# A hybrid decoder trunk: prompt probabilities turned in blocks of 32 by VectorE, their products with the values on 32-row tiles, and the decays computed ahead of the scores

## The chip, the core and the metric

The kernel runs on one core of one Trainium2 chip. The time is the device time of one execution in microseconds; several executions are timed and the median counts. The kernel before takes 1083.68 us, the median of 3 runs from 1083.01 to 1084.06 us.

## What is computed

One inference step of a decoder trunk of 2 layers at width 1024, in float32, for 256 prompt tokens and 8 samples of 4 new tokens each: 288 token columns in all. Each layer is

```python
xn = rmsnorm(x, norm1_g); z = xn @ w_in + b_in        # 4368 columns, split over four branches
log_a = log_sigmoid(a_lr @ w_alpha2 + b_alpha) / 16   # branch A: decays of gated linear attention
q_in, k_neg = q * exp(bcum), k * exp(-bcum)           # bcum: running sum of log_a in chunks of 64
k_last = k * exp(b_last - bcum)                       # o = tril(q_in k_neg') v + q_in S
o_d = softmax(qd kd' / 8, band of 128, sinks) @ vd    # branch D: 8 query heads, 2 kv heads of 64
x = x + (sum_b sigmoid(xn W_gate_b + b_gate_b) * (o_b W_branch_b)) @ W_out
x = x + SwiGLU(rmsnorm(x, norm2_g))
```

Branch B is a gMLP spatial gate, branch C a causal depthwise convolution of width 31 with a layer norm. In branch D a prompt query sees the 128 keys up to its own: the first 128 queries read one block of 128 keys (8 heads, 128 x 128 probabilities each), the next 128 queries read two (8 heads, 128 x 256). The outputs are the new activations and the new states and caches.

## The kernel before, in words

Activations lie with features on partitions and the 288 tokens in the free dimension. Weights come as blocks of 128 x 1024 float32 through a ring of four slots: SP loads a block into `raw` (`load`, L338 to L343), ScalarE (ACT) rounds it to `w_hi` (`split`, L917 to L923), GpSimd (POOL) or VectorE (DVE) subtracts to `w_lo` (L1781, L1289), and TensorE (PE) runs three passes for each 128 x 128 unit, L443, L444 and L448, with 288 columns each. A layer has 34 blocks of `w_in` (Z), 32 of the gates, 16 of the branches, 8 of `w_out`, 44 of gate/up and 24 of down. The result of a block lies in one of two (later four) PSUM banks until ACT or DVE drains it.

Everything else of a layer, the mixers, is threaded between the blocks. On PE and ACT a generator `mixers` is advanced once after every block, and runs on to the first step whose number in the table `STEP` is above the block just done; a step with a smaller number than the one ahead of it follows at once. So `probs_s_turned=35` makes one long visit behind block 35: the samples' transposes (L547, L549), the prompt's (L554, L563), the samples' product with values (L572, L578), the prompt's (L587, L591), `decay_in` (L599), and the transposes of branch A's values (L458, L610). On DVE the order is fixed by `CONV_RUNS`: so many of the convolution's steps (two instructions on bank 7 each, L1372), then the next piece of `mixers`, and again. DVE's instructions in that stretch are not tied to blocks but to semaphores alone.

For the prompt's attention PE writes scores into banks 2 to 5 (L519, L541), DVE scales and masks them and takes maxima, ACT takes exponentials with row sums (L1013), and DVE divides (`softmax_out`, L1417 to L1422). Then PE turns the probabilities, 24 transposes of 128 x 128 into PSUM, ACT copies them out in three copies of 1024 columns (L1026, L1028, L1030), and PE multiplies by the values `vt` (tokens on partitions) in six products of 512 columns with 64 outputs each:

```python
pe.matmul(ps[r, 4, :], vt[:, 0, r], prob0_t[:, 512 * kvh:512 * kvh + 512], start=True, stop=True)
...
mm = pe.matmul(ps[r, 5, :], vt[:, a, r], prob1_t[:, a, 512 * kvh:512 * kvh + 512],
               start=a == 0, stop=a == 1)
```

The decays come after that: PE's `decay_in` (L599) into banks 2 and 3, ACT's bias, Abs, Exp and Ln (L1048 to L1053), DVE's minimum, subtraction, two scans, a copy and four subtractions (L1481 to L1494), ACT's three exponentials (L1060 to L1063), DVE's products (L1500 to L1506), and PE's `att_in` (L623) behind block 41. `chunks` (L648) follows behind block 43, and three state steps (L670) behind blocks 44 to 46.

A float32 product appears in the trace as two records for each instruction of the program; a transpose and the three block passes as one.

Of the kernel before, what the change touches and what calls it, by code (L numbers as in the profile page):

```python
# [27 lines left out]
P = 128  # L28
TS = DEC_B * DEC_T
# [58 lines left out]
for _name, _n in (("eps6", 1), ("eps5", 1), ("heads", TS), ("of_head", P), ("ident", P), ("upper", P), ("band", 2 * P),  # L88
# [10 lines left out]
    chunk1=44, chunk2=45, chunk3=46, gla_spread=53, n1_sums=0, n1_rstd=0, n1_sums0=3, n1_rstd0=3, c_gate0=12,  # L99
    lr_sums=8, c_gate=8, qk_sq=14, qk_sums=14, qk_rstd=3, qk_turned=15, scores0=25, tok_copied=27, scores1=9,  # L100
    exp0=20, exp1=25, probs_turned=21, probs_copied=31, prompt_pv=26, prompt_od=25, smp_scores=27, conv0=35,
    conv1=48, exp_s=33, probs_s_turned=35, probs_s_copied=32, smp_pv=26, smp_od=36, decay_in=24, decay_log=22,
    v_copied=40, decay_exp=35, att_in=41, k_copied=43, gelu=46, chunks=43, smp_old=33, old_out=44, smp_out=47,
# [3 lines left out]
    in1=66, in2=66, in3=73, v_turn=3, k_turn=42, probs1_turned=0)  # L107

CONV_RUNS = (8, 1, 0, 2, 5, 2, 0, 2, 4, 1, 12, 3, 4, 3, 1, 4, 6, 5, 2, 4, 9, 10, 8, 9, 10, 7, 3, 8, 2, 0, 3, 5,
             2, 0, 5, 1, 0, 11, 2, 4, 2, 3, 6, 5, 0, 6, 7, 4, 13, 0, 11, 13, 7, 3)  # L110
# [30 lines left out]
def trunk_program(nc, dram):  # L141
# [3 lines left out]
    with ctx:  # L145
# [71 lines left out]
        prob0_t = prob_t[:, 0:1024]  # L217
        prob1_t = prob_t[:, 1024:3072].rearrange("p (a n) -> p a n", a=2)
# [5 lines left out]
        bcum, e_pos, k_neg, e_last = gl[:, 0], gl[:, 1], gl[:, 2], gl[:, 3]  # L224
# [109 lines left out]
        def _(sp):  # L334
# [44 lines left out]
            for l in range(DEPTH):  # L379
                g0 = l * BLOCKS  # L380
                for b in range(NZ):
# [4 lines left out]
                    if b in (24, 30):  # L386
# [49 lines left out]
        def _(pe):  # L436
# [33 lines left out]
            def mixers(l, l1):  # L470
# [29 lines left out]
                yield from at("qk_turned")  # L500
                pe.wait_ge(E("qk_rstd"), l1)
# [8 lines left out]
                pe.wait_ge(E("qk_done"), l1)  # L510
                for k in range(2):
                    pe.transpose(ps[:, 6, k * P:(k + 1) * P], z[:, D_V, k * P:(k + 1) * P], c("ident"))
# [38 lines left out]
                yield from at("probs_turned")  # L551
                pe.wait_ge(E("probs0"), l1)
                for h in range(8):
                    mm = pe.transpose(ps[:, 2 + h // 4, (h % 4) * P:(h % 4 + 1) * P], prob0[:, h, :], c("ident"))  # L554
                mm.then_inc(E("probs0_turned"), 1)
                yield from at("probs1_turned")
                pe.wait_ge(E("probs1"), l1)
                for a in range(2):
                    if a:
                        pe.wait_ge(E("probs0_copied"), l1)  # L560
                    for h in range(8):
                        kvh, j = h // 2 % 2, 2 * (h // 4) + h % 2
                        mm = pe.transpose(ps[:, 4 - 2 * a + kvh, j * P:(j + 1) * P],  # L563
                                          prob1[:, h, a * P:(a + 1) * P], c("ident"))
                    mm.then_inc(E("probs1_turned"), 1)
# [17 lines left out]
                pe.wait_ge(E("probs1_copied"), l1)  # L583
                pe.wait_ge(E("tok_copied"), l1)
                for kvh in range(2):
                    r = slice(64 * kvh, 64 * kvh + 64)
                    pe.matmul(ps[r, 4, :], vt[:, 0, r], prob0_t[:, 512 * kvh:512 * kvh + 512], start=True, stop=True)  # L587
                for a in range(2):
                    for kvh in range(2):
                        r = slice(64 * kvh, 64 * kvh + 64)  # L590
                        mm = pe.matmul(ps[r, 5, :], vt[:, a, r], prob1_t[:, a, 512 * kvh:512 * kvh + 512],  # L591
                                       start=a == 0, stop=a == 1)
# [1365 lines left out]
```

## Time and profile before

| | before |
|---|---|
| median of 3 runs | 1083.68 us (1083.01 to 1084.06) |
| the profiled execution's own time | 1083.58 us |
| its span | 1081.8 us |
| PE busy | 1076.5 us, 100% |
| PE weight loads busy | 1055.2 us, 98% |
| DVE busy | 706.8 us, 65% |
| ACT busy | 591.7 us, 55% |
| POOL busy | 451.9 us, 42% |
| share of PE in the chain that ended last | 98% |

The span runs from the first to the last instruction of the profiled execution; 1.8 us of its own time lie around the span. The timeline view merges neighbouring records of one line: the first column is the start of the first, the second the time from there to the end of the last, and "x8" their count. Matmuls overlap, so that the step from one start to the next tells what a group costs, and not its length.

### The profile page before, as it was taken

The page shows a single profiled execution, that of the slowest core. Times are in us where ns is not written, and L with a number is a line of the kernel's source. Part 1 is how long each engine was busy: PE and PEld are TensorE (multiplying, and loading weights), DVE is VectorE, ACT ScalarE, POOL GpSimd, SP SyncE. Part 2 cuts the span into 40 slices and gives each one's busy share as a digit, 9 for nine tenths or more (in the row PEclk, how much of TensorE's full clock was granted, in tenths as well). Part 3 has the DMA queues.
Part 4 walks back from the last instruction along what each step waited for, and adds up shares of the span by engine and source line. Part 5 has one row for each costly group of instructions (what it writes and reads, how often), then busy time and mean ns, then how long its engine had stood idle before and what let it go on. Part 6 is the DMA issues. An engine that isn't in the chain of part 4 may idle for free.

```text
span 1081.8 us, 20569 instructions
## 1 busy us (share of the span) xinstructions
PE 1076.5 (100%) x8587; PEld 1055.2 (98%) x8587; DVE 706.8 (65%) x1019; ACT 591.7 (55%) x900; POOL 451.9 (42%) x251
## 2 busy tenths in 40 slices
PE   9999999999999999999999999999999999999999
PEld 8999989999999999999999998999999999999998
DVE  7698689565775555555549856795567765555543
ACT  6555674777455444444446456657765464444431
POOL 2777655673732111101177866657737221111000
PEclk9999999999999999999999999999999999999999
DMA  8755444444556766555554544434554655555552
GB/s 262 283 176 168 143 146 128 128 148 155 175 170 197 204 205 191 169 164 171 178 149 157 169 161 152 149 119 144 150 157 153 224 166 173 158 167 163 180 172 83
DMA packets 62492, 181.46 MB, mean 168 GB/s; under 512 B 16544, under 2 KB 19232, under 8 KB 61728
## 3 DMA queue, kind: packets, MB, share of 16 engines
q1 hardware_dynamic: 61392, 176.07, 52.3%
q10 hardware_dynamic: 1008, 4.08, 1.0%
q8 instruction: 68, 1.11, 0.4%
q14 instruction: 24, 0.20, 0.1%
HBM read 174.90 MB, written 7.27 MB: 168 GB/s over the span
## 4 chain that ended last, share of the span: by engine, by line
PE 98%; DMA 1%; ACT 0%; POOL 0%; DVE 0%; SPq 0%; issue 0%; POOLq 0%
PE ps L443 31%; PE ps L448 30%; PE ps L444 30%; DMA x<-in_x 1%; PE ps L463 0%; PE ps L648 0%; PE ps L541 0%; PE ps L765 0%; PE ps L591 0%; PE ps L458 0%; PE ps L670 0%; PE ps L599 0%; PE ps L736 0%; PE ps L486 0%; PE ps L563 0%; PE ps L519 0%
## 5 line engine op out<-in xcount | busy, mean ns | idle before, releaser
L443 PE MATMUL ps<-x_hi,w_hi 128*128 128x288 f32 x1952 | 583.0, 299 | 1.1 <-POOL x_lo L1776 0.5
L444 PE MATMUL ps<-x_lo,w_hi 128*128 128x288 f32 x1952 | 575.8, 295 | 0.0
L448 PE MATMUL ps<-x_hi,w_lo 128*128 128x288 f32 x1952 | 574.0, 294 | 0.0
L923 ACT ACTIVATE w_hi<-raw 128x1024 fp32r<-128x1024 f32 x314 | 325.8, 1051 | 144.3 <-PE ps L448 126.7
L1781 POOL TENSOR_TENSOR w_lo<-raw,w_hi 128x1024 fp32r<-128x1024 f32 x129 | 331.7, 2583 | 160.7 <-ACT w_hi L923 160.3
L443 PEld LDWEIGHTS ps<-x_hi,w_hi 128*128 128x128 f32 x1952 | 365.7, 187 | 7.7 <-issue 4.5
L448 PEld LDWEIGHTS ps<-x_hi,w_lo 128*128 128x128 f32 x1952 | 367.5, 188 | 0.0
L444 PEld LDWEIGHTS ps<-x_lo,w_hi 128*128 128x128 f32 x1952 | 366.5, 188 | 0.3
L1289 DVE TENSOR_TENSOR w_lo<-raw,w_hi 128x1024 fp32r<-128x1024 f32 x185 | 232.5, 1258 | 118.8 <-ACT w_hi L923 118.8
L1805 POOL TENSOR_TENSOR work<-work,rs 128x288 f32<-128x288 f32 x44 | 35.7, 810 | 237.5 <-ACT work L1250 237.5
L448 PE MATMUL ps<-h_hi,w_lo 128*128 128x288 f32 x352 | 104.4, 296 | 0.0
L443 PE MATMUL ps<-h_hi,w_hi 128*128 128x288 f32 x352 | 104.0, 296 | 0.0
L444 PE MATMUL ps<-h_lo,w_hi 128*128 128x288 f32 x352 | 102.6, 292 | 0.0
L1372 DVE SCALAR_TENSOR_TENSOR ps<-hist_p,prm,ps 128x256 f32<-128x256 f32 x240 | 96.8, 482 | 0.3
L1250 ACT ACTIVATE work<-work 128x288 f32<-128x288 f32 x44 | 19.6, 445 | 107.8 <-DVE work L1736 107.7
L1800 POOL TENSOR_TENSOR zg<-zg 128x288 f32<-128x288 f32 x48 | 53.3, 1132 | 48.5 <-DVE zg L1696 48.4
L928 ACT ACTIVATE zg<-ps,prm 128x288 f32<-128x288 f32 x52 | 25.9, 498 | 79.7 <-PE ps L448 79.7
L1766 POOL TENSOR_TENSOR work<-work 128x288 f32<-128x288 f32 x21 | 25.6, 1217 | 100.8 <-ACT work L1157 100.8
L444 PEld LDWEIGHTS ps<-h_lo,w_hi 128*128 128x128 f32 x352 | 67.1, 191 | 0.0
L443 PEld LDWEIGHTS ps<-h_hi,w_hi 128*128 128x128 f32 x352 | 66.1, 188 | 0.0
L448 PEld LDWEIGHTS ps<-h_hi,w_lo 128*128 128x128 f32 x352 | 66.0, 187 | 0.0
L934 ACT ACTIVATE zg<-ps,prm 128x288 f32<-128x288 f32 x64 | 31.7, 495 | 57.3 <-PE ps L448 57.1
(262 smaller groups left out, 1055.2 us busy)
## 6 DMA issues: line engine op xcount, KB each, us to landing
raw<-in_w_up SPq DMA_DIRECT2D x88, 512.0 KB, 4.1
raw<-in_w_z SPq DMA_DIRECT2D x66, 512.0 KB, 3.6
raw<-in_w_gate SPq DMA_DIRECT2D x64, 512.0 KB, 3.6
raw<-in_w_branch SPq DMA_DIRECT2D x32, 512.0 KB, 3.6
raw<-in_w_down SPq DMA_DIRECT2D x32, 512.0 KB, 3.7
raw<-in_w_out SPq DMA_DIRECT2D x16, 512.0 KB, 3.6
raw<-in_w_down SPq DMA_DIRECT2D x16, 384.0 KB, 3.2
kv<-in_state ACTq DMA_DIRECT2D x2, 1024.0 KB, 5.2
```

Of the source, the lines that this page charges most:

```text
L443: pe.matmul(out, wh, rh, start=start, stop=False)
L444: pe.matmul(out, wh, rl, start=False, stop=False)
L448: return pe.matmul(out, w_lo[:, slot, u * UNIT:(u + 1) * UNIT], rh, start=False, stop=stop)
L923: act.activation(w_hi[:, slot, :], raw[:, slot, :], ACT.Copy).then_inc(hi_done, 1)
L928: ins = act.activation(z[:, t, :], ps[:, t % 2, 0:T], ACT.Identity, bias=p("b_in", t))
L934: act.activation(gate[:, t, :], ps[:, t % 2, 0:T], ACT.Identity, bias=p("b_gate", t)).then_inc(bank_free[t % 2], 1)
L1289: dve.tensor_tensor(w_lo[:, slot, :], raw[:, slot, :], w_hi[:, slot, :].bitcast(f32), ALU.subtract)\
L1372: ins = dve.scalar_tensor_tensor(out=acc, in0=src, scalar=w, in1=acc, op0=ALU.mult, op1=ALU.add)
L1766: pool.tensor_tensor(sq[:, 0, :], sq[:, 0, :], sq[:, k, :], ALU.add).then_inc(squares, 1)
L1781: pool.tensor_tensor(w_lo[:, slot, :], raw[:, slot, :], w_hi[:, slot, :].bitcast(f32), ALU.subtract).then_inc(lo_pool, 1)
L1800: pool.tensor_tensor(gate[:, d, :], gate[:, d, :], gate[:, t, :], ALU.add).then_inc(summed, 1)
L1805: pool.tensor_tensor(gate_s[:, k % 2, :], gate_s[:, k % 2, :], rs[:, :], ALU.mult).then_inc(gate_ready, 1)
```

## The change

Four things, all in the mixers.

1. The prompt's probabilities are no longer turned by PE. DVE turns them, each block of 32 x 32 by itself, from the first half of `work` to the second, one instruction for the first query block (1024 columns) and one for the second (2048 columns). ACT's three copies go.
2. The product with the values runs on tiles of 32 rows. The values are laid out anew by 16 small DMAs a layer on SP's queue, from `vt` to `v_rows`, which lies in gate tiles that are free then; SP waits for `tok_copied` ahead of them, and they stand ahead of the loads of gate blocks 0 and 1. PE's row tile q (partitions 32q to 32q+31) takes the queries 32q to 32q+31 of both query blocks, writes to bank 2+q, and adds up over the key blocks of 32 inside the band: q+1 for the first query block and 5 for the second, for two kv heads (column tiles of 64). The turns go round over the four row tiles. The product moves from behind block 35 to behind block 36.
3. The decays are computed ahead of the scores: `decay_in` on PE moves into the visit behind block 15, into banks 6 and 7 (conv's first step on bank 7 now waits for `decay_y`), ACT's part to blocks 16 and 17, DVE's to between the rotary part and the scores, with the minimum and the subtraction in one instruction and without the copy; `decays` and `to_last` lie in gate tiles. ACT's three exponentials stay at block 35.
4. The steps behind move: `probs_s_turned` to 32, `exp_s` to 29, the prompt's second exponentials to 31, `v_turn` and `att_in` to 38, `k_turn` to 40, `chunks` to 41, the state steps to 42 to 44; `CONV_RUNS` is another table. The transposes of branch A's values write to banks 2 and 3 in place of 4 and 5, and the wait for `v_copied` moves from `att_in` to `k_turn`.

```diff
-    exp0=20, exp1=25, probs_turned=21, probs_copied=31, prompt_pv=26, prompt_od=25, smp_scores=27, conv0=35,
+    exp0=20, exp1=31, prompt_pv=36, prompt_od=37, smp_scores=27, conv0=36,
...
+        v_rows = zg[:, NZ + 4 * KC - 4:NZ + 4 * KC, :].rearrange("p a t -> p (a t)")[:, 0:1024]\
+            .rearrange("p (c n) -> p c n", n=P)
+        decays = zg[:, NZ + 3 * KC:NZ + 3 * KC + 2, :]
+        to_last = zg[:, NZ + 3 * KC + 2:NZ + 3 * KC + 4, :]
...
+                def value_rows(q):
+
+                    for j in range(4):
+                        sp.dma_start(v_rows[TS * q:TS * q + TS].rearrange("p (a j) n -> p a j n", j=4)[:, :, j, :],
+                                     vt[TS * j:TS * j + TS, :, :]).then_inc(E("v_rows_in"), 16)
+
                 for b in range(4 * KC):
+                    if b == 0:
+                        sp.wait_ge(E("tok_copied"), l + 1)
+                    if b < 2:
+                        value_rows(2 * b)
+                        value_rows(2 * b + 1)
                     load(row("w_gate", l * 4 * KC + b), g0 + G0 + b, 8)
...
-                for h in range(8):
-                    mm = pe.transpose(ps[:, 2 + h // 4, (h % 4) * P:(h % 4 + 1) * P], prob0[:, h, :], c("ident"))
...
-                        mm = pe.transpose(ps[:, 4 - 2 * a + kvh, j * P:(j + 1) * P],
-                                          prob1[:, h, a * P:(a + 1) * P], c("ident"))
...
+                for turn in range(9):
+                    for q in range(4):
+                        keys = [(0, k) for k in range(q + 1)] + [(1, k) for k in range(q, q + 5)]
+                        if turn >= len(keys):
+                            continue
+                        rows = slice(TS * q, TS * q + TS)
+                        blk, k = keys[turn]
+                        for kvh in range(2):
+                            r = slice(64 * kvh, 64 * kvh + 64)
+                            if blk:
+                                probs = heads1[rows, kvh, :, :, TS * k:TS * k + TS]
+                                out = ps[r, 2 + q, P:2 * P].rearrange("p (i u n) -> p i u n", i=2, u=2)
+                            else:
+                                probs = heads0[rows, kvh, :, TS * k:TS * k + TS]
+                                out = ps[r, 2 + q, 0:P].rearrange("p (j n) -> p j n", j=4)
+                            mm = pe.matmul(out, v_rows[rows, k, r], probs, start=k == (q if blk else 0),
+                                           stop=k == (q + 4 if blk else q))
...
+                dve.wait_ge(E("probs0"), l1)
+                dve.transpose(prob0_t, prob0).then_inc(E("probs0_turned"), 1)
...
+                dve.wait_ge(E("probs1"), l1)
+                dve.transpose(prob1_t, prob1).then_inc(E("probs1_turned"), 1)
```

How the order moves. First PE in the first layer, the visits around the product with the values (`work` holds the probabilities, `vt` and `zg` of the new product the values). Before, one visit behind block 35:

```order
L547 MATMUL ps<-cst,zg 128x128 x2
L549 MATMUL ps<-cst,zg 32x128 x2
L554 MATMUL ps<-cst,work 128x128 x8
L563 MATMUL ps<-cst,work 128x128 x16
L572 MATMUL ps<-zg,vs 64x8x4x4 x2
L578 MATMUL ps<-zg,kv 64x4x4 x16
L587 MATMUL ps<-work,vt 64x512 x2
L591 MATMUL ps<-work,vt 64x512 x4
L599 MATMUL ps<-lr,w_a 128x288 x2
L458 MATMUL ps<-cst,zg 32x128 x16
L610 MATMUL ps<-cst,zg 128x128 x8
```

Now, behind block 36 (L463, L458 are the passes of the blocks around it; the samples' transposes stand behind block 32, branch A's behind block 38):

```order
L463 MATMUL ps<-x_hi,w_lo 128x288
L577 MATMUL ps<-zg,vs 64x8x4x4 x2
L583 MATMUL ps<-zg,kv 64x4x4 x16
L608 MATMUL ps<-work,zg 64x128 x60
L458 MATMUL ps<-x_hi,w_hi 128x288
```

24 transposes and 6 products of 512 columns have gone, 60 products of 128 columns have come, and one visit has become three.

Second DVE in the first layer, from the division of the first query block's probabilities to behind that of the second's. Before:

```order
L1421 TENSOR_TENSOR work<-work,small 128x1024
L1372 SCALAR_TENSOR_TENSOR ps<-hist_p,prm,ps 128x256 x4
L1418 TENSOR_TENSOR small<-small 128x2
L1419 RECIPROCAL small<-small 128x2
L1421 TENSOR_TENSOR zg<-zg,small 128x320
L1372 SCALAR_TENSOR_TENSOR ps<-hist_p,prm,ps 128x256 x8
L1418 TENSOR_TENSOR small<-small 128x8
L1419 RECIPROCAL small<-small 128x8
L1421 TENSOR_TENSOR work<-work,small 128x2048
L1372 SCALAR_TENSOR_TENSOR ps<-hist_p,prm,ps 128x256 x20
```

Now:

```order
L1430 TENSOR_TENSOR work<-work,small 128x1024
L1493 STREAM_TRANSPOSE work<-work 128x1024
L1381 SCALAR_TENSOR_TENSOR ps<-hist_p,prm,ps 128x256 x6
L1427 TENSOR_TENSOR small<-small 128x2
L1428 RECIPROCAL small<-small 128x2
L1430 TENSOR_TENSOR zg<-zg,small 128x320
L1381 SCALAR_TENSOR_TENSOR ps<-hist_p,prm,ps 128x256 x10
L1427 TENSOR_TENSOR small<-small 128x8
L1428 RECIPROCAL small<-small 128x8
L1430 TENSOR_TENSOR work<-work,small 128x2048
L1501 STREAM_TRANSPOSE work<-work 128x2048
L1381 SCALAR_TENSOR_TENSOR ps<-hist_p,prm,ps 128x256 x18
```

The first transpose and two more convolution instructions now stand ahead of the samples' division (the row with `zg`), for which PE waits.

Third SP's queue in the first layer, around the first gate block. Now (before, the two rows with `vt` are not there, and the gate loads stand together):

```order
L393 DMA out_v_sample<-in_cache_v 8x15872
L347 DMA raw<-in_w_z 128x1024 x3
L399 DMA zg<-vt 32x2x128 x8
L347 DMA raw<-in_w_gate 128x1024
L399 DMA zg<-vt 32x2x128 x8
L347 DMA raw<-in_w_gate 128x1024 x31
L347 DMA raw<-in_w_branch 128x1024 x16
```

Each of the first two gate loads has 8 small transfers ahead of it in the queue.

## Rows read from the trace of the kernel before

**Rows 1.** The page: span, busy time of PE, and its granted clock by slice.
```profile
span 1081.8 us, 20569 instructions
PE 1076.5 (100%) x8587; PEld 1055.2 (98%) x8587; DVE 706.8 (65%) x1019; ACT 591.7 (55%) x900; POOL 451.9 (42%) x251
...
PEclk9999999999999999999999999999999999999999
```

**Rows 2.** The waits of PE over the whole span: total, times, longest (us).
```profile
PE ps L771 <- DVE zg_r L1619: 1.2, 1, 1.2
PE ps L443 <- POOL x_lo L1776: 0.5, 1, 0.5
```

**Rows 3.** Timeline of PE, the visit behind block 35 of the first layer.
```profile
132.80 1.04 PE L554 MATMUL ps<-cst,work 128*128 128x128 f32 x8
133.76 2.29 PE L563 MATMUL ps<-cst,work 128*128 128x128 f32 x16
135.98 0.43 PE L572 MATMUL ps<-zg,vs 32*64 32x128 f32 x4
136.34 1.11 PE L578 MATMUL ps<-zg,kv 128*64 128x16 f32 x32
137.30 1.06 PE L587 MATMUL ps<-work,vt 128*64 128x512 f32 x4
138.19 1.89 PE L591 MATMUL ps<-work,vt 128*64 128x512 f32 x8
140.00 1.24 PE L599 MATMUL ps<-lr,w_a 128*128 128x288 f32 x4
141.17 0.54 PE L458 MATMUL ps<-cst,zg 128*32 128x128 f32 x12
```

**Rows 4.** Timeline of PE around products on 32-row tiles with 64 outputs.
```profile
225.09 0.29 PE L448 MATMUL ps<-x_hi,w_lo 128*128 128x288 f32 x1
225.31 1.21 PE L736 MATMUL ps<-work 32*64 32x128 f32 x64
226.45 0.40 PE L443 MATMUL ps<-x_hi,w_hi 128*128 128x288 f32 x1
226.69 0.30 PE L444 MATMUL ps<-x_lo,w_hi 128*128 128x288 f32 x1
```

**Rows 5.** Groups by shape on PE: busy us, mean ns.
```profile
L690 PE MATMUL ps<-kv,work 128*32 128x128 f32 x64 | 2.2, 276 | 0.0
```

**Rows 6.** Timeline of DVE, first layer.
```profile
80.21 1.82 DVE L1436 STREAM_SHUFFLE work<-zg 128x1440 f32<-128x1440 f32 x1
...
97.57 1.23 DVE L1443 SCALAR_TENSOR_TENSOR work<-ps,cst 128x1024 f32<-128x1024 f32 x1 [2.94 <-PE ps L519]
...
115.88 1.66 DVE L1372 SCALAR_TENSOR_TENSOR ps<-hist_p,prm,ps 128x256 f32<-128x256 f32 x4
125.36 1.56 DVE L1418 TENSOR_TENSOR small<-small 128x2 f32<-128x2 f32 x1 [7.82 <-ACT small L1009]
...
127.15 0.49 DVE L1421 TENSOR_TENSOR zg<-zg,small 128x320 f32<-128x320 f32 x1
...
131.41 2.29 DVE L1421 TENSOR_TENSOR work<-work,small 128x2048 f32<-128x2048 f32 x1
```

**Rows 7.** Timeline of ACT, first layer: the drain of block 32, two copies from PSUM.
```profile
122.96 0.50 ACT L928 ACTIVATE zg<-ps,prm 128x288 f32<-128x288 f32 x1 [1.75 <-PE ps L448]
...
133.00 0.38 ACT L1021 ACTIVATE zg<-ps 128x256 f32<-128x256 f32 x1 [2.30 <-PE ps L549]
```

**Rows 8.** ACT's copy of values; SP's gate loads, small stores (ns), landing (us).
```profile
103.16 0.37 ACT L994 ACTIVATE vt<-ps 128x256 f32<-128x256 f32 x1
...
105.76 6.03 SPq L343 DMA_DIRECT2D raw<-in_w_gate  x2
...
L414 SPq DMA_DIRECT2D out_v_sample<-vs x2: 731/738/745, 322.4 to 857.1; - x2
...
raw<-in_w_gate SPq DMA_DIRECT2D x64, 512.0 KB, 3.6
```

More of the change, by code:

```diff
@@ L500, in mixers @@
                 yield from at("qk_turned")
+                pe.wait_ge(small_in, l1 * 48)
+                for k in range(2):
+                    mm = pe.matmul(ps[:, 6 + k, 0:T], w_a2[:, k * P:(k + 1) * P], lr[:, :], start=True, stop=True)
+                mm.then_inc(E("decay_in"), 1)
                 pe.wait_ge(E("qk_rstd"), l1)
@@ L582, in mixers @@
                 yield from at("prompt_pv")
[L583 to L592, printed above, removed]
@@ L593, in mixers @@
-                mm.then_inc(E("prompt_pv"), 1)
-                yield from at("decay_in")
-                pe.wait_ge(E("lr_ready"), l1)
-                pe.wait_ge(small_in, l1 * 48)
-                for k in range(2):
-                    mm = pe.matmul(ps[:, 2 + k, 0:T], w_a2[:, k * P:(k + 1) * P], lr[:, :], start=True, stop=True)
-                mm.then_inc(E("decay_in"), 1)
+                pe.wait_ge(E("probs0_turned"), l1)
+                pe.wait_ge(E("probs1_turned"), l1)
+                pe.wait_ge(E("v_rows_in"), l1 * 256)
@@ L609, in mixers @@
                     for a in range(2):
-                        mm = pe.transpose(ps[:, 4 + a, h * P:(h + 1) * P], z[:, A_V + h, a * P:(a + 1) * P], c("ident"))
+                        mm = pe.transpose(ps[:, 2 + a, h * P:(h + 1) * P], z[:, A_V + h, a * P:(a + 1) * P], c("ident"))
                 mm.then_inc(E("v_turned"), 1)
                 yield from at("att_in")
-                pe.wait_ge(E("v_copied"), l1)
                 pe.wait_ge(E("k_neg_done"), l1)
@@ L991, in mixers @@
                 rstd(l, [r5[:, 0, :], r5[:, 1, 0:QUARTER]], [ps[:, 2, 0:T], ps[:, 3, 0:QUARTER]], HD, "eps6", "qk_rstd")
+                yield from at("decay_y")
+                act.wait_ge(E("decay_in"), l1)
+                for k in range(2):
+                    ins = act.activation(decays[:, k, :], ps[:, 6 + k, 0:T], ACT.Identity, bias=p("b_alpha", k))
+                ins.then_inc(E("decay_y"), 1)
+                yield from at("decay_log")
+                act.wait_ge(E("decay_y"), l1)
+                link(act.activation(to_last, decays, ACT.Abs), l)
+                link(act.activation(to_last, to_last, ACT.Exp, scale=-1.0), l)
+                act.activation(to_last, to_last, ACT.Ln, bias=1.0).then_inc(E("decay_log"), 1)
                 yield from at("tok_copied")
@@ L1440, in mixers @@
                 yield
+                dve.wait_ge(E("decay_log"), l1)
+                link(dve.scalar_tensor_tensor(out=to_last, in0=decays, scalar=0.0, in1=to_last, op0=ALU.min,
+                                              op1=ALU.subtract), l)
+                for k in range(2):
+                    ins = dve.tensor_tensor_scan(decays[:, k, :], c("seg", T), to_last[:, k, :], 0.0, ALU.mult, ALU.add)
+                ins.then_inc(E("decay_sum"), 1)
+                dve.wait_ge(E("decay_sum"), l1)
+                for k in range(2):
+                    v, w = to_last[:, k, 0:SEQ].rearrange("p (n i) -> p n i", i=64), decays[:, k, 0:SEQ].rearrange("p (n i) -> p n i", i=64)
+                    dve.tensor_tensor(v, w[:, :, 63:64].to_broadcast([P, NSEG, 64]), w, ALU.subtract)
+                    v, w = to_last[:, k, SEQ:T].rearrange("p (n i) -> p n i", i=DEC_T), decays[:, k, SEQ:T].rearrange("p (n i) -> p n i", i=DEC_T)
+                    ins = dve.tensor_tensor(v, w[:, :, DEC_T - 1:DEC_T].to_broadcast([P, DEC_B, DEC_T]), w, ALU.subtract)
+                ins.then_inc(E("last_diff"), 1)
+                yield
                 dve.wait_ge(E("scores0"), l1)
```

97 lines of the change are left out of this document (32 added, 65 removed).

## The prediction

> **What bounds the kernel now.** I read the page first. PE is busy for 1076.5 of 1081.8 us and its granted clock is full in all 40 slices [rows 1]. Then the waits of PE: the longest is 1.2 us, at the start; four groups in all, under 2.5 us together [rows 2]. So PE is the bound in every stage, and the two questions are how much PE time the change takes out, and whether PE has to wait for something that nobody waited for until now. Work that leaves ACT, or comes to DVE, counts only through the second question.
>
> **What PE loses.** The timeline of the visit behind block 35 gives the costs from start to start [rows 3]. The 8 transposes of the first query block: 133.76 - 132.80 = 0.96 us. The 16 of the second: 135.98 - 133.76 = 2.22 us. The two products of 512 columns (4 records): 138.19 - 137.30 = 0.89 us. The four others (8 records): 140.00 - 138.19 = 1.81 us. Together 5.88 us a layer. The stretch is the same in both layers, so 11.8 us.
>
> **What PE gets.** 60 products of 128 columns a layer, 120 records, on eight tiles (four of rows by two of columns). The trace has the same shape once a layer, L736: 32 rows, 64 outputs, 128 columns, also dealt round over the four row tiles and the two column tiles, each row tile into a bank of its own. Its 64 records take 226.45 - 225.31 = 1.14 us [rows 4]. That is eight records for each tile, 0.142 us for a record on its tile, or 0.285 us for a round of 16 records. Other rows agree that it is the tile that limits: a transpose of 128 columns takes 2.22 / 16 = 0.139 us on the whole array [rows 3]. The new work is uneven. Row tile 3 has 4 + 5 = 9 key blocks in its queue, row tile 0 has 6. The sequence has 9 turns, and the last three serve three, two and one row tiles only; a turn with fewer tiles isn't shorter if the tile limits. So 9 x 0.285 = 2.57 us a layer. The bound from below is a queue that is limited by the number of records: 120 / 64 x 1.14 = 2.14 us. Accumulation over several products into the same place is new here against L736, but L690 does it over two products on four column tiles, and its 64 records keep PE busy for 2.2 us, 0.034 us each or 0.138 us on its tile [rows 5]. I take 2.57 us, since the last turns can't be filled by another tile.
>
> The bound from above within the same picture is a price for each record. The 32 records of 16 columns of L578 take 137.30 - 136.34 = 0.96 us, 0.030 us each though their columns are few [rows 3]. At that price 120 records cost 3.6 us. They run on two tiles, L736's on eight, and L736 is the nearer row with 0.018 us each.
>
> The page "TensorEngine Tiling (Array Packing)" of the Trainium skill, section "Instruction Overhead", states an overhead of about 60 cycles for each matmul, which at 2.4 GHz is 25 ns, or an estimated 3.0 us for 120 records and a time of about 1078.3 us. The 0.018 us of L736 speak against it as a floor for records that follow each other on different tiles [rows 4].
>
> **One visit more.** The last pass before L736 starts 0.22 us ahead of it, where passes start 0.133 us apart, and the first pass behind it takes 0.24 us until the next [rows 4]. A visit costs 0.09 + 0.11 = 0.20 us beside its own work. Before there were visits behind blocks 35, 41, 42 and 43; now behind 32, 36, 38, 40 and 41. That is one more: +0.20 us a layer.
>
> **What only moves on PE.** `decay_in` costs 141.17 - 140.00 = 1.17 us wherever it stands [rows 3]; it joins a visit that was there. The samples' transposes, branch A's and `att_in` keep their shapes. From block 15 to block 32 PE is 1.17 us later than before, which I use below. 0.
>
> **The sum.** -5.88 + 2.57 + 0.20 = -3.11 us a layer, -6.2 us in both. From the profiled execution's 1083.58 us this gives 1077.4 us. The median stands 0.10 us above that execution, which is less than the runs differ; I give 1077.4 us for the median too.
>
> **Covers that must hold.**
>
> *Samples' transposes behind block 32.* This is the tightest one. They wait for `probs_s` of DVE. Block 32 ended at about 122.9 us (ACT waited for it with its drain at 122.96 [rows 7]), so now at about 122.9 + 1.17 = 124.1 us. DVE started its last four convolution instructions ahead of the samples' division at 115.88 and was through them at about 117.5 us, then stood for 7.82 us waiting for ACT's exponentials [rows 6]. These move from ACT's place 33 to 29, so the wait goes and DVE's own work sets the time: 117.5, + 1.2 us as its scores come later, + 0.8 us for two more convolution instructions ahead of the samples' scores, + the first transpose, + 0.8 us for six in place of four behind it, + 127.15 + 0.49 - 125.36 = 2.28 us for the division. A DVE transpose isn't in the trace. Its nearest relative is the shuffle of L1436, 1.82 us for 1440 columns, 1.26 ns a column [rows 6]; it gives 1.3 us for 1024 and 2.6 us for 2048 columns. So `probs_s` stands at 123.8 us, 0.3 us ahead of PE; 1.4 us more is in hand where the 1.56 us of the tiny L1418, which is mostly a wait at a start, does not come back. In the second layer only four convolution instructions stand where ten stood. I charge 0 and keep 1 us for the range.
>
> *The product behind block 36.* It starts at about 132.2 + 1.2 + 3.2 + 1.2 + 1.0 = 138.8 us (block 35's old end, `decay_in`, one block of 24 passes at 0.133 us, the samples' transposes with their visit, the samples' product). DVE reaches the second transpose at 123.8 + 4.0 (ten convolution instructions) + 0.7 + 2.3 (L1421 with 2048 columns [rows 6]) = 130.8 us and ends it at 133.4 us. 5 us in hand.
>
> *The decays on DVE ahead of the scores.* One instruction of 576 columns, two scans and four subtractions of 576 together: 1728 columns at L1443's 1.2 ns [rows 6] give 2.1 us, with their starts and port waits perhaps 4, and the four convolution instructions that stood there are gone. DVE had waited 2.94 us for PE's scores in the first layer [rows 6], and PE comes 1.17 us later. Hidden, at the worst by a few tenths.
>
> *ACT.* It loses three copies and gets no work. In the first layer its `conv_out` at block 36 waits for the last of DVE's 60 instructions, some 4 us. It blocks the drain of block 36, which PE needs to begin block 38, 3 us after the wait is over; weights are split three blocks ahead.
>
> *SP.* 16 small transfers a layer. The nearest issue in the trace is 0.74 us for a small store, so 8 of them take up to 5.9 us. Values are copied by 103.5 us, now 104.7; the first gate load went out at 105.76 [rows 8], and now goes at 111 us at the latest, the second at 117. ACT splits them at about 119 and 122.5 us, and they land in 3.6 us [rows 8]; the weights are in hand in time or up to a microsecond late on ACT, which has 6 us ahead of PE. The values land long before 138.8 us. 0.
>
> **The rivals.**
>
> 1. *DVE's transpose costs twice the shuffle's rate, or a port wait comes on top.* Then `probs_s` is at 125.1 us, 1.0 us late, the second transpose ends at 137 us, ACT's exponentials of the decays and `conv_out` slide by 4 us, and the drain of block 36 comes late for block 38 by 1 to 2 us, in the first layer above all. Sum +2 to +3 us: 1079.4 to 1080.4 us. For it: several DVE instructions take longer than their columns (the 1.56 us above). Against: the shuffle in the same trace shows none of that. 0.12.
> 2. *A price for each record*, by L578's 0.030 us: 3.6 in place of 2.57 us, so 1079.5 us. Against it L736. 0.06.
> 3. *Slower: the row tiles don't run together.* The moving operand is read here in four pieces of 32 columns, and each place is added to by several products. If only the two column tiles overlap, a pair of products takes 2 x 0.142 us, 30 pairs 8.5 us a layer, and the sum is -5.88 + 8.52 + 0.20 = +2.84 us a layer: 1089.3 us. It turns slower from a round of (5.88 - 0.20) / 9 = 0.63 us on, more than twice L736's 0.285 us. 0.04.
> 4. *The saving is taken back by a wait.* The chain ACT, DVE, PE between blocks 32 and 41 is laid out anew in both layers; one late step of 2 to 3 us in each gives 1081.5 to 1084 us. PE had nothing like it before [rows 2]. 0.05.
>
> **Numbers.** Forecast as summed, 0.73. The range: from below, 2.14 in place of 2.57 us and shorter records on the busiest tile bring 1 to 1.5 us: 1075.8 us. From above, rivals 1 and 2: 1080.8 us. That leaves out rivals 3 and 4. A measurement of this kernel can tell about 0.2% (2.2 us) from no change. Faster by more than that, below 1081.5 us: 0.90. Within: 0.05. Slower, above 1085.8 us: 0.05.
>
> **What would show it.** In the changed kernel's timeline of PE the new line's 120 records should take 2.1 to 2.6 us from their start to the next pass, no L554 and L563, and five visits. PE's waits should stay under 3 us; a wait of PE for DVE at the samples' transposes behind block 32 would be rival 1, one at block 38 for ACT too. DVE's two transposes should read 1.3 and 2.6 us. I am wrong if the new products take over 3 us a layer, or if PE waits more than 1 us at any of the moved steps.

## The result, and the profile after

The changed kernel takes 1096.62 us (median of 4 runs, 1095.77 to 1097.63), against 1083.41 us for the kernel before in the same series: 1.0122 times as long, with an interval of 1.011 to 1.0134. I had forecast 1077.4 us. It is slower by 13 us where I had it faster by 6.

The page of the changed kernel first: the span, PE's busy time, and the rows by slice of PE and of its granted clock (tenths).

```profile
span 1094.1 us, 20933 instructions
PE 1073.4 (98%) x8755; PEld 1055.9 (97%) x8755; DVE 734.9 (67%) x1019; ACT 585.1 (53%) x894; POOL 450.2 (41%) x251
PE   9999799999999999999999997999999999999999
PEclk9999899999999999999999998999999999999999
```

PE has less to do than before, 1073.4 against 1076.5 us [rows 1], but it is no longer busy from end to end: one slice in each layer reads 7, and in the same slices the granted clock reads 8. PE's waits (total, times, longest, us) give the place:

```profile
PE ps L567 <- DVE zg L1430: 13.7, 2, 6.9
PE ps L458 <- ACT zg L938: 1.8, 3, 0.7
```

The first row is the two visits of the samples' transposes behind block 32 (L567): 6.9 us in each layer for `probs_s` of DVE. That is the cover that I had called the tightest. The others hold, up to small waits for ACT's drains; e3 below, in which DVE isn't late, doesn't have them. Stretches around the two waits (busy us and instructions of PE, PEld, DVE, ACT, POOL, then the granted clock, DMA share and GB/s):

```profile
120.00:128.00 8.00, 5.08 (x39) 4.84 (x37) 7.79 (x9) 3.28 (x11) 5.19 (x3) 1.00 0.55 191
128.00:134.00 6.00, 2.05 (x9) 1.93 (x10) 5.93 (x16) 4.76 (x14) 4.15 (x2) 0.50 0.30 85
134.00:140.00 6.00, 6.00 (x45) 6.00 (x44) 5.90 (x9) 1.45 (x2) 1.92 (x2) 0.93 0.25 93
668.00:674.00 6.00, 0.89 (x5) 0.77 (x5) 5.90 (x12) 5.28 (x16) 2.99 (x2) 0.73 0.11 33
```

DVE is busy all through them, so PE waits for an engine that has too much in front of the step. And while PE stands its clock falls to the lower of its two levels (1.2 GHz), and it stays there for 2.9 us after PE has work again, so a wait of PE costs more than its own length:

```profile
125.08:127.98 2.90, 0.00 (x1) 0.00 (x0) 2.80 (x6) 2.66 (x10) 0.11 (x1) 1.00 0.59 184
127.98:134.81 6.83, 2.86 (x13) 2.74 (x14) 6.76 (x18) 4.78 (x14) 4.73 (x2) 0.50 0.27 77
```

What DVE did, in the timeline of the first layer (start, duration, line, operation, shapes):

```profile
94.22 2.96 DVE L1452 SCALAR_TENSOR_TENSOR zg<-zg 128x576 f32<-128x576 f32 x1
97.21 5.61 DVE L1455 TENSOR_TENSOR_SCAN zg<-cst,zg 128x288 f32<-128x288 f32 x2
...
103.74 1.22 DVE L1466 SCALAR_TENSOR_TENSOR work<-ps,cst 128x1024 f32<-128x1024 f32 x1
...
112.94 1.50 DVE L1421 TENSOR_TENSOR small<-small,prm 128x2 f32<-128x2 f32 x1
114.48 2.32 DVE L1422 TENSOR_SCALAR small<-small 128x2 f32<-128x2 f32 x1
...
126.89 1.25 DVE L1493 STREAM_TRANSPOSE work<-work 128x1024 f32<-128x1024 f32 x1
...
131.40 0.49 DVE L1430 TENSOR_TENSOR zg<-zg,small 128x320 f32<-128x320 f32 x1
```

The decays run from 94.22 to 103.74 us: 9.5 us for what I had put at 2.1 to 4. The scores start at 103.74 us instead of the forecast 98.8. A further 3 us is lost in small instructions: L1422 works on two columns and takes 2.32 us, where its like took 0.17 us in the kernel before. `probs_s` is done at 131.9 us; I had 123.8. POOL in the same stretch is subtracting weight blocks, 2.4 us each when alone:

```profile
89.21 13.00 POOL L1791 TENSOR_TENSOR w_lo<-raw,w_hi 128x1024 fp32r<-128x1024 f32 x4 [0.22 <-ACT w_hi L933]
...
112.03 4.75 POOL L1791 TENSOR_TENSOR w_lo<-raw,w_hi 128x1024 fp32r<-128x1024 f32 x2 [5.04 <-ACT w_hi L933]
```

The two small instructions of DVE end at 114.44 and 116.80 us; POOL's two instructions, which began at 112.03, end near 114.4 and at 116.78 us. So each DVE instruction seems to stand until the POOL instruction beside it is over. The decays lie beside POOL's group of four in the same way. POOL's own four take 3.25 us each there, but that isn't the decays' doing alone: the same group took 12.03 us in the kernel before, 3.0 us each, beside the rotation products.

In the second layer three things come together:

```profile
606.08 0.87 DVE L1383 TENSOR_SCALAR ps<-hist_p,prm 128x256 f32<-128x256 f32 x2 [5.62 <-ACT zg L1005]
...
628.42 2.20 DVE L1452 SCALAR_TENSOR_TENSOR zg<-zg 128x576 f32<-128x576 f32 x1
630.66 5.66 DVE L1455 TENSOR_TENSOR_SCAN zg<-cst,zg 128x288 f32<-128x288 f32 x2
...
639.24 6.35 DVE L1381 SCALAR_TENSOR_TENSOR ps<-hist_p,prm,ps 128x256 f32<-128x256 f32 x16
645.50 1.21 DVE L1466 SCALAR_TENSOR_TENSOR work<-ps,cst 128x1024 f32<-128x1024 f32 x1
```

The convolution now waits 5.62 us until ACT has drained `decay_y` from the bank that it needs (L1005), the decays take 10.8 us (628.42 to 639.24), and 24 convolution instructions stand between the last rotation product and the scores (8 at 625.29 and the 16 here), where the kernel before has 6. At 0.395 us each those 18 are 7.1 us more. The kernel before had 14.96 us of idle time ahead of its scores in this layer; 5.6 + 10.8 + 7.1 = 23.5 us is more than that.

The new product came out near its forecast. Its row in the timeline, and the next pass:

```profile
148.02 2.31 PE L608 MATMUL ps<-work,zg 32*64 32x128 f32 x120
150.26 0.40 PE L458 MATMUL ps<-x_hi,w_hi 128*128 128x288 f32 x1
```

150.26 - 148.02 = 2.24 us for 120 records, 0.019 us each (forecast 2.57 us).

### The profile page after: what moved, and what is told of

Its sections match the earlier page's. It is cut to its first block, busy times and chain, and to the rows that moved or that the text cites. A ratio compares the mean times of both kernels' runs of the same rounds, so it can differ in the third digit from the quotient of the medians.

```text
span 1094.1 us, 20933 instructions
## 1 busy us (share of the span) xinstructions
PE 1073.4 (98%) x8755; PEld 1055.9 (97%) x8755; DVE 734.9 (67%) x1019; ACT 585.1 (53%) x894; POOL 450.2 (41%) x251
## 4 chain that ended last, share of the span: by engine, by line
PE 84%; DVE 13%; ACT 1%; DMA 1%; issue 0%; POOL 0%; SPq 0%; DVEq 0%; ACTq 0%; POOLq 0%
PE ps L458 27%; PE ps L463 26%; PE ps L459 26%; DVE ps L1381 3%; DVE zg L1455 1%; DVE work L1355 1%; DVE zg L1447 1%; DVE zg L1448 1%; DVE small L1422 1%; DVE work L1446 1%; DVE small L1421 1%; DMA x<-in_x 1%; DVE zg L1452 0%; DVE small L1487 0%; DVE work L1482 0%
## 5 line engine op out<-in xcount | busy, mean ns | idle before, releaser
L458 PE MATMUL ps<-x_hi,w_hi 128*128 128x288 f32 x1952 | 584.7, 300 | 3.2 <-ACT zg L938 1.8
L463 PE MATMUL ps<-x_hi,w_lo 128*128 128x288 f32 x1952 | 575.0, 295 | 0.0
L933 ACT ACTIVATE w_hi<-raw 128x1024 fp32r<-128x1024 f32 x314 | 325.7, 1051 | 145.9 <-PE ps L463 126.9
L458 PEld LDWEIGHTS ps<-x_hi,w_hi 128*128 128x128 f32 x1952 | 367.0, 188 | 10.6 <-issue 7.0
L463 PEld LDWEIGHTS ps<-x_hi,w_lo 128*128 128x128 f32 x1952 | 368.6, 189 | 0.0
L463 PE MATMUL ps<-h_hi,w_lo 128*128 128x288 f32 x352 | 104.4, 296 | 0.0
L458 PE MATMUL ps<-h_hi,w_hi 128*128 128x288 f32 x352 | 104.0, 296 | 0.0
L458 PEld LDWEIGHTS ps<-h_hi,w_hi 128*128 128x128 f32 x352 | 66.1, 188 | 0.0
L463 PEld LDWEIGHTS ps<-h_hi,w_lo 128*128 128x128 f32 x352 | 66.0, 187 | 0.0
L938 ACT ACTIVATE zg<-ps,prm 128x288 f32<-128x288 f32 x52 | 25.7, 495 | 65.6 <-PE ps L463 65.6
```

The source lines that it names most:

```text
L458: pe.matmul(out, wh, rh, start=start, stop=False)
L463: return pe.matmul(out, w_lo[:, slot, u * UNIT:(u + 1) * UNIT], rh, start=False, stop=stop)
L933: act.activation(w_hi[:, slot, :], raw[:, slot, :], ACT.Copy).then_inc(hi_done, 1)
L938: ins = act.activation(z[:, t, :], ps[:, t % 2, 0:T], ACT.Identity, bias=p("b_in", t))
```

## The experiments

All times are medians, in us; each ratio is to the kernel before, timed in the same series. The entries of `STEP` that an experiment changes are collected in one or two lines of its diff.

**e1, less work for GpSimd.** Theory A: DVE's instructions stand because of GpSimd's, and that alone makes PE wait. Rival B: DVE has too much work ahead of the scores, whatever GpSimd does. In blocks 24 to 35 of each layer GpSimd subtracts 8 of 1024 columns only; the rest of `w_lo` keeps old values, so this kernel leaves out a part of the computation.

```diff
+ n = 8 if 24 <= g % BLOCKS < 36 else SLOT
- pool.tensor_tensor(w_lo[:, slot, :], raw[:, slot, :], w_hi[:, slot, :].bitcast(f32), ALU.subtract)
+ pool.tensor_tensor(w_lo[:, slot, 0:n], raw[:, slot, 0:n], w_hi[:, slot, 0:n].bitcast(f32), ALU.subtract)
```

> GpSimd's w_lo for blocks 24 to 35 of each layer is written in its first 8 columns of 1024 only (the rest keeps old values), so GpSimd is nearly free while VectorE has the decays and the softmax; all else as changed. Theory A (VectorE's decays and small softmax operations wait for GpSimd there, and that makes the samples' probabilities late): the piece from the decays' first operation to the scores takes 3 to 4 us in place of 9.5 us (first layer) and 10.8 us, the tiny operations fall from 1.5 and 2.3 us to 0.2 us, PE's wait at the samples' transposes falls from 13.7 us to under 3 us, and the time from 1096.6 to 1077 to 1082 us. Rival B (the 32x32 transposes and the new order are too much work for VectorE as such): the piece and the wait stay, 1094 us or more.

Measured: 1075.78 us, 0.9927 [0.991, 0.9943]. That is 20.8 us less than the changed kernel, and PE has no wait at L567. DVE's timeline:

```profile
89.30 0.73 DVE L1455 TENSOR_TENSOR_SCAN zg<-cst,zg 128x288 f32<-128x288 f32 x1
...
98.68 1.23 DVE L1466 SCALAR_TENSOR_TENSOR work<-ps,cst 128x1024 f32<-128x1024 f32 x1 [7.66 <-PE ps L539]
...
108.11 0.17 DVE L1422 TENSOR_SCALAR small<-small 128x2 f32<-128x2 f32 x1
```

A scan takes 0.73 us (2.8 in the changed kernel), the two-column instruction 0.17 (2.32), and the scores start when PE has them, with 7.66 us of DVE to spare (1.46 us in the second layer). The edit frees more than the decays: the three rotation products ahead of them in the first layer take 1.66 us each in place of 3.7, so 6.2 us of the 7.66 come from there. The decays themselves take 3.1 us in both layers, as expected. A holds and B falls; that it is the decays which matter, e3 shows. The forecast's order of steps was good; its durations on DVE were those of an idle GpSimd.

**e2, later visits.** Can DVE's lateness be absorbed by moving PE's visits, with DVE's order as in the change?

```diff
- probs_s_turned=32, probs_s_copied=33, smp_pv=36, prompt_pv=36, smp_od=37, prompt_od=37, decay_exp=35, conv0=36
+ probs_s_turned=35, probs_s_copied=35, smp_pv=37, prompt_pv=37, smp_od=38, prompt_od=38, decay_exp=38, conv0=39
- v_turn=38, att_in=38, v_copied=39, k_turn=40, k_copied=41, chunks=41, chunk1=42, chunk2=43, chunk3=44
+ v_turn=39, att_in=40, v_copied=41, k_turn=41, k_copied=42, chunks=42, chunk1=43, chunk2=44, chunk3=45
```

On ACT the exponentials of the decays and `conv0` move behind the prompt's output.

> As changed, with PE's and ScalarE's steps from the samples' transposes on put behind later blocks (samples' transposes 35 in place of 32, both products with values 37, branch A's values 39, att_in 40, k_turn 41, chunks 42); VectorE's order is unchanged. Theory A: VectorE is as slow in the decays as before this edit, but PE does not wait for it: PE's wait there under 1 us in all, its clock full in all slices, and the PE saving of the forecast shows: 1076 to 1079 us. Rival C (something besides that wait costs the time, such as the clock or the small transfers): 1084 us or more with no wait at the samples' transposes.

Measured: 1087.93 us, 1.0038 [1.0023, 1.0053]. It is 8.7 us less than the change, but over 1084 us, where I had 1076 to 1079 us by theory A. By the words of the expectation this is rival C: no wait at the samples' transposes, and over 1084 us. Another wait has come. PE's waits, then ACT's timeline:

```profile
PE ps L458 <- ACT zg L938: 7.5, 5, 2.8
```

```profile
116.68 0.43 ACT L1027 ACTIVATE zg<-zg,small 128x160 f32<-128x160 f32 x1 [3.61 <-DVE small L1423]
...
117.61 0.48 ACT L938 ACTIVATE zg<-ps,prm 128x288 f32<-128x288 f32 x1
...
118.94 0.48 ACT L938 ACTIVATE zg<-ps,prm 128x288 f32<-128x288 f32 x1
...
125.07 0.51 ACT L1033 ACTIVATE work<-work,small 128x256 f32<-128x256 f32 x1 [4.70 <-DVE small L1423]
```

ACT stands 3.61 and 4.70 us in front of exponentials whose shifts DVE delivers late (L1423), with block drains (L938) queued behind them; two drains then follow 1.3 us apart, where a block of 24 passes takes 3.2 us. PE can't begin a block whose bank isn't drained. My expectation had moved the step that waited for DVE and had forgotten the steps before it that wait for DVE too.

**e8, the exponentials later as well.** This tests that reading.

```diff
- exp0=20, exp_s=29, exp1=31
+ exp0=22, exp_s=31, exp1=33
```

> The kernel of the late visits (e2, 1087.9 us), with ScalarE's exponentials two blocks later as well (first block's probabilities 22, samples' 31, second block's 33), so that ScalarE doesn't stand in front of DVE's late sums while z banks wait to be drained. If that standing is what e2 lost by: PE's wait for ScalarE's drains falls from 7.5 us to under 2 us, time 1075 to 1080 us. If something else costs it: above 1084 us.

Measured: 1084.17 us (1081.77 to 1086.27 in 10 runs), 1.0004 [0.9994, 1.0014]. PE's waits:

```profile
PE ps L567 <- DVE zg L1430: 1.8, 1, 1.8
PE ps L658 <- DVE work L1530: 1.5, 1, 1.5
PE ps L458 <- ACT zg L938: 0.4, 1, 0.4
```

The wait for drains falls from 7.5 to 0.4 us, so that reading of the wait is right. The time falls by 3.8 us only, not by the 8 to 13 that I expected, and 1084.17 us lies just in the range that I had given to another cause. 1.8 and 1.5 us of waits come back at the two steps above; the profiled execution took 1081.98 us, 2.2 us under the median, and where that difference goes isn't shown. Moving the steps that wait for a late DVE doesn't cure it here.

**e3, the decays late on DVE.** The other cure: DVE does the decays behind its second 32x32 transpose, with the steps that need them up to two blocks later (and the runs of the convolution cut to fit), and the exponentials of the decays behind the prompt's output on ACT.

```diff
- dve.wait_ge(E("decay_log"), l1)
...
- ins.then_inc(E("last_diff"), 1)
  dve.wait_ge(E("scores0"), l1)
...
  softmax_out(l, l1, slice(8, 16), prob1, "probs1")
...
+ dve.wait_ge(E("decay_log"), l1)
...
+ ins.then_inc(E("last_diff"), 1)
- att_in=38, decay_exp=35, conv0=36, v_copied=39, k_turn=40, k_copied=41, chunks=41
+ att_in=40, decay_exp=37, conv0=38, v_copied=40, k_turn=41, k_copied=42, chunks=42
```

> As changed, but VectorE's part of the decays stands behind the second 32x32 transpose in place of ahead of the scores (and ScalarE's exponentials and the steps of branch A one or two blocks later). The samples' transposes stay behind block 32. Theory A: the samples' probabilities come 5 us earlier in both layers, PE's wait there is 1 to 6 us in place of 13.7 us, 1079 to 1085 us. Rival B (transposes and order): the wait stays above 9 us, 1090 us or more.

Measured: 1075.86 us, 0.9928 [0.9913, 0.9943]. The same as e1, with the whole computation: 7.9 us faster than the kernel before, and better than the 1079 to 1085 us that I expected. PE's granted clock is 1.0 throughout and its waits are those of the kernel before. DVE:

```profile
98.89 1.23 DVE L1451 SCALAR_TENSOR_TENSOR work<-ps,cst 128x1024 f32<-128x1024 f32 x1 [4.54 <-PE ps L538]
...
108.31 0.17 DVE L1421 TENSOR_SCALAR small<-small 128x2 f32<-128x2 f32 x1
...
133.37 2.98 DVE L1489 SCALAR_TENSOR_TENSOR zg<-zg 128x576 f32<-128x576 f32 x1
136.39 5.63 DVE L1492 TENSOR_TENSOR_SCAN zg<-cst,zg 128x288 f32<-128x288 f32 x2
```

The decays are as slow as ever (2.98 and 5.63 us, GpSimd is at work there too), but nobody waits for them. And the small instructions are back at 0.17 us without being touched: DVE, in step with PE again, meets gaps of GpSimd there. So a part of the 8 us was a consequence of the lateness. The convolution's wait of 5.62 us and the 24 convolution instructions ahead of the second layer's scores are there in e3 too, and DVE still stands 4.54 us in front of those scores.

**e6, DVE's order alone.** As e3, but PE's visits stay where the change has them; ACT's exponentials of the decays stand behind the prompt's output, as in e3. The diff is to e3.

```diff
- att_in=40, k_turn=41, v_copied=40, k_copied=42, chunks=42, chunk1=43, chunk2=44, chunk3=45
+ att_in=38, k_turn=40, v_copied=39, k_copied=41, chunks=41, chunk1=42, chunk2=43, chunk3=44
```

> The kernel of the late decays (e3), but with PE's visits where the changed kernel has them: only DVE's order is changed (decays behind the second 32x32 transpose), and ScalarE's exponentials of the decays stand behind the prompt's output as they must. Theory A, the cause is DVE's work ahead of the scores alone: samples' probabilities at 122 to 124 us, no wait of over 0.5 us at the samples' transposes; att_in at block 38 has to wait for decays that end at 142 us and the exponentials behind them, 1 to 3 us a layer, time 1076 to 1082 us. Theory C, the visits' places are a cause of their own: above 1084 us.

Measured: 1079.66 us (1077.79 to 1081.17), 0.9965 [0.9954, 0.9976]. As A has it. Of the 20.8 us, DVE's order gives back 17.0 without the later visits. The other 3.8 go with a wait for the decays at their new place. The profiled execution took 1081.17 us, and its span is 5.2 us over e3's: 2.6 us are this wait, and PE's busy time is 2.3 us more (1071.7 against 1069.4), with a granted clock of 0.997:

```profile
PE ps L631 <- DVE work L1511: 2.6, 1, 2.6
```

**e4, `decay_y` earlier.** How much does the convolution's new wait cost? The product `decay_in` and its drain move ahead of the q and k sums; the cut shows ACT's part.

```diff
- yield from at("qk_rstd")
...
  yield from at("decay_y")
...
+ yield from at("qk_rstd")
```

> As changed, but PE's decay_in and ScalarE's bias step stand in the visit behind block 14 in place of 15 and 16, so that the convolution's new wait for decay_y ends earlier. Theory D (in the second layer that new wait of 5.6 us makes all of the lateness): VectorE's wait falls from 5.6 to under 3 us, PE's wait in the second layer falls from 6.8 us by as much, 1090 to 1094 us; the first layer's 6.9 us stays. If VectorE's wait is no part of the cause: 1096 to 1097 us.

Measured: 1092.38 us, 1.0083 [1.0068, 1.0098]. 4.2 us less than the change. The convolution's wait falls from 5.62 to 1.10 us, and PE's at L567 from 13.7 to 11.2 us (6.8 us of it in the first layer, as before):

```profile
602.54 0.87 DVE L1382 TENSOR_SCALAR ps<-hist_p,prm 128x256 f32<-128x256 f32 x2 [1.10 <-ACT zg L1000]
```

So this wait is a real share of the second layer's lateness, and not the main one. e3 has the same wait (5.6 us) at no cost, since DVE has time to spare behind it.

**e5, GpSimd's instruction in four pieces.** If DVE stands until the running GpSimd instruction has ended, shorter instructions must shorten the stands, with the same work on both engines.

```diff
+ for n in range(0, SLOT, SLOT // 4):
-     pool.tensor_tensor(w_lo[:, slot, :], raw[:, slot, :], ...)
+     ins = pool.tensor_tensor(w_lo[:, slot, n:n + SLOT // 4], raw[:, slot, n:n + SLOT // 4], ...)
```

> The changed kernel, with GpSimd's subtraction of a weight block (1024 columns, 2.4 us) cut into four instructions of 256 columns, in all blocks; the same work. Theory A, a DVE instruction stands until the GpSimd instruction that is running has ended: no instruction of DVE then stands for more than some 0.6 us. The two-column instruction that took 2.32 us takes at most 0.8, the decays of the first layer take under 7 us (9.5 in the changed kernel), the samples' probabilities come 4 to 6 us sooner, PE's wait at their transposes falls from 13.7 us to 1 to 6 us in both layers together, time 1079 to 1087 us. Theory B, DVE's waits are set by how much of the time GpSimd is at work, whatever the length of its instructions: nothing changes, 1094 to 1098 us.

Measured: 1084.13 us (1081.95 to 1086.3 in 10 runs), 1.0003 [0.9994, 1.0013]; 12.5 us less than the change. PE's wait at L567 is 3.0 us. DVE in the first layer, and POOL beside it:

```profile
86.75 2.33 DVE L1455 TENSOR_TENSOR_SCAN zg<-cst,zg 128x288 f32<-128x288 f32 x2
...
102.27 3.13 DVE L1421 TENSOR_TENSOR small<-small,prm 128x8 f32<-128x8 f32 x1
...
111.34 0.63 DVE L1421 TENSOR_TENSOR small<-small,prm 128x2 f32<-128x2 f32 x1
112.01 0.68 DVE L1422 TENSOR_SCALAR small<-small 128x2 f32<-128x2 f32 x1
```

```profile
100.46 4.92 POOL L1792 TENSOR_TENSOR w_lo<-raw,w_hi 128x256 fp32r<-128x256 f32 x7
...
111.22 2.13 POOL L1792 TENSOR_TENSOR w_lo<-raw,w_hi 128x256 fp32r<-128x256 f32 x3 [2.85 <-ACT w_hi L933]
```

The two scans take 2.33 us (5.61), the two-column instruction 0.68 (2.32), near one piece of 0.7 us. `probs_s` is done at 126.9 us, 5.0 us sooner. Theory A's numbers hold. The time stays 8.3 us above e3's, and the waits in the profile account for a part of that only. One row doesn't fit theory A: the instruction at 102.27 stands for 3.13 us, to the end of a chain of seven pieces, and its like does in the second layer (3.17 us). So DVE doesn't always get its turn between two GpSimd instructions that follow each other at once.

**e7, the new product row tile by row tile.** Here the reading behind 2.57 us is tested: that row tiles run together only when they are dealt out in turn. The diff is to e3.

```diff
- for turn in range(9):
-     for q in range(4):
+ for q in range(4):
+     for turn in range(9):
```

> The kernel of the late decays (e3), with the 120 records of the new product dealt out row tile by row tile (all of row tile 0, then 1, ...) and not round over the four. By the prediction's reading (a row tile does one pair of records in 0.285 us, half of that for two column tiles that overlap: 0.142 us) only the two column tiles then overlap: 60 pairs at 0.142 us are 8.5 us a layer in place of 2.3, +12.4 us in both, 1088 us. If the order doesn't matter, or the price is per record (0.019 us), it stays at 1075.9 us.

Measured: 1091.64 us, 1.0077 [1.006, 1.0094] of the kernel before, and 15.8 us more than e3's 1075.86. PE's timeline:

```profile
138.45 7.84 PE L607 MATMUL ps<-work,zg 32*64 32x128 f32 x120
146.22 0.61 PE L457 MATMUL ps<-x_hi,w_hi 128*128 128x288 f32 x1
146.63 0.44 PE L458 MATMUL ps<-x_lo,w_hi 128*128 128x288 f32 x1
```

and the product's records alone in windows, cut where the granted clock changes (busy us and records of PE and PEld, then the clock, DMA share and GB/s):

```profile
138.45:141.60 3.15, 3.15 (x72) 3.15 (x74) 1.00 0.69 220
141.60:146.22 4.62, 4.62 (x54) 4.29 (x49) 0.50 0.75 308
```

The product takes 146.22 - 138.45 = 7.8 us in place of 2.24, with 8.5 expected. That the two are so near is luck. At the full clock 72 of the 120 records start in 3.15 us, 0.044 us each where dealing round has 0.019, and at this pace the whole product would take an estimated 5.3 us. From 141.60 us on, with PE busy without a gap, the clock is granted at its lower level, and the other 48 records take 4.6 us (the 54 of the second row count those still under way). So the order by itself is worth an estimated 3.0 us a layer, not the 6.2 that I expected, and the lower clock inside the product 2.5 us. It lasts behind the product: the passes start 0.24 us apart instead of 0.133 up to 151.67 us. Those 5.5 us hold 23 passes that would have taken 3.1, so 2.4 us a layer; 2 x (5.5 + 2.4) = 15.8 us.

## Why the prediction was wrong, by its own steps

**The step that failed** is the cover "The decays on DVE ahead of the scores": 2.1 us of columns, "with their starts and port waits perhaps 4 [...] Hidden, at the worst by a few tenths". The instructions took 9.5 us in the first layer and 10.8 in the second. I had priced them by columns at the rate of L1443, a row that reads PSUM and one SBUF tensor and takes 1.23 us with GpSimd idle (e1) as with it at work, and taken the 2.94 + 1.17 us of cover as enough. e1 (GpSimd nearly idle) and e3 (decays elsewhere) each take away the whole loss of 20.8 us, e5 12.5 us of it. What GpSimd does to an instruction with two SBUF inputs stood in the trace of the kernel before already, near the rows that I read; first that row, then its like in e1:

```profile
85.51 3.75 DVE L1438 TENSOR_TENSOR zg<-zg,cst 128x1440 f32<-128x1440 f32 x1
```

```profile
84.57 1.66 DVE L1447 TENSOR_TENSOR zg<-zg,cst 128x1440 f32<-128x1440 f32 x1
```

Its 2.6 ns a column would have given 4.5 us for the 1728 columns, over my "perhaps 4" and still half of what came, since each instruction pays by itself: the three that lie beside GpSimd's group in the first layer take 8.6 us, the four behind it, with GpSimd idle, 0.9 us.

The first layer, by its sum: scores 4.9 us later than forecast (103.74 against 98.8), and from the scores to `probs_s` 28.15 us where I had counted 25.0, by the small instructions that now fall beside GpSimd. Together 8.1 us. The cover had 0.3 us in hand (0.2, as the terms for `probs_s` add up to 123.9 and not 123.8), and PE itself came 1.0 us later than forecast, at 125.1 us. PE waited 6.87 us.

The second layer I had hardly worked out. I named the four convolution instructions that stand where ten stood behind the scores and not the 24 that stand ahead of them where 6 stood (7.1 us), nor that the convolution's bank now waits for `decay_y` (5.6 us; e4 shows it as 4.2 us of the time). The idle 14.96 us of the kernel before would have covered each of the three alone.

**From wait to time.** The changed kernel's span is 19.9 us over e3's. PE's waits are 13.7 + 1.8 us of this, with 0.5 us of a small one for an operand of DVE, and its busy time is 1073.4 against 1069.4 us for as many instructions, which I put down to the lower clock. So the lateness in each layer cost nearly 10 us, of which the stand at L567 is 6.9.

**What held.** PE's sum, in its total. Here a visit costs the time from the last pass ahead of it to the next pass behind it, less one pass of 0.133 us. The first layer's visits that the change touches cost 0.96 + 10.67 + 0.91 + 1.33 + 3.20 = 17.07 us in the kernel before. In e3 they cost 1.94 + 0.36 + 3.74 + 1.95 + 0.91 + 1.33 + 2.91 = 13.14 us: -3.93 us a layer, with -3.11 forecast. The difference has three parts: the product at 2.24 in place of 2.57 us; `decay_in`, which costs 0.98 us inside another visit and not 1.17; and 0.29 us less at a later visit of chunk sums (L648 before). -3.11 - 0.33 - 0.19 - 0.29 = -3.92 us. e3 has one visit more than the forecast had, and e1, which has the forecast's visits, comes to 13.23 us, so the 0.20 us for a visit more doesn't show. The clean gain is 7.9 us a run. DVE's transposes took 1.25 us for 1024 and 2.31 us for 2048 columns (forecast 1.3 and 2.6). In e3 ACT, SP and the values' small transfers show in no wait of PE.

**The rivals.** Rival 1 named the right symptom, PE waiting at L567, by a wrong cause: the transposes ran as forecast, and the port wait that it mentions fell on other instructions and made `probs_s` 8.1 us late, where it had 1.3. Rival 2 fell with 0.019 us for a record. The Trainium skill's page "TensorEngine Tiling (Array Packing)", section "Instruction Overhead", gives an estimated 3.0 us if its overhead is counted once for each record, and 2.24 us disagrees with that. Counted once for each of the program's 60 instructions it would be an estimated 1.5 us, and the trace doesn't speak against it. Rival 3 is not what happened. e7 shows that the order of the records matters, but not at its price: an estimated 5.3 us at the full clock against 8.5, and the lower clock brings it to 7.8. Rival 4 is the case that came: "one late step of 2 to 3 us in each". It was 6.9 us in each, and I had given it 0.05 and no mechanism; the time came out 12.6 us above its upper end of 1084. "PE had nothing like it before" was no evidence, since DVE had been idle 2.94 and 14.96 us ahead of the steps that the change fills.

## What to carry to other kernels

Price an added VectorE instruction by a row of its own kind (same operation, same number of SBUF inputs) beside the same work of GpSimd, not by its columns, and where GpSimd is busy allow each such instruction the length of a whole GpSimd instruction, however small it is. Where work goes ahead of a step that PE waits for, write down for each layer everything that stands between the last idle time and that step, before and after: the same edit had 4 us of cover in one layer and a different queue in the other. Put work with a late consumer late (e3), rather than moving the consumers of everything else (e2, e8), and charge a stand of PE for the lower clock that goes with it (some 2 us beside each 6.9 us here).

## What the runs showed of the hardware

- **VectorE beside GpSimd.** An instruction of two columns took 0.17 us with GpSimd idle, 0.68 us beside instructions of 256 columns and 2.32 us beside such of 1024 columns; a scan of 288 columns 0.73, 1.2 and 2.8 us. The convolution instructions, which read PSUM and an SBUF tensor, started 0.40 us apart in the changed kernel as in e1 and e5, and the 32x32 transposes, with one SBUF input, took 1.25 and 2.31 us in all three. The Trainium skill's page "SBUF — State Buffer", section "SBUF: two separate sides", says that VectorE instructions with two SBUF inputs or in a two-port mode share a port pair with GpSimd under an exclusive lock for a whole instruction. The rows above agree with it. Read beforehand against POOL's row of 2.4 us an instruction, that rule would have priced the seven instructions of the decays at up to an estimated 2.4 us more each, 19 us in all at the most; 9.5 and 10.8 us came. The 3.13 us of e5, four pieces long, it doesn't explain; why VectorE doesn't get its turn there stays open.
- **TensorE's clock.** It fell to the 1.2 GHz level during the 6.87 us that PE stood (1.00 from 125.08 to 127.98 us, 0.50 from there to 134.81 us, PE with work again from 131.95 us on). It fell as well with PE busy without a gap, while it worked on one row tile at a time (e7: 1.00 and then 0.50, in two stretches with PE busy 3.15 of 3.15 and 4.62 of 4.62 us). The same 120 records dealt round the row tiles in 2.24 us left it at 1.00.
